# Transposes inside the first output projection, and three projections as one list of GEMM steps

### Which function is being tuned?

```
x1 = x + o_fox @ w_out1                       # after the FoX attention
c, kr = latent(rms_norm(x1, g_kv) @ w_dkv)    # 512 + 64 columns, shared latent and rotary key
proj = rms_norm(x1, g_mla) @ w_mla            # 512 columns of query latent, 2048 of gates
q = rms_norm(proj[:, :512], g_qa) @ w_uq      # 16 heads of 128 + 64, then norm and rotation
kn, v = expand(c, w_ukv)                      # per head
y = x1 + (mla_attention(q, kn, kr, v) * silu(gate)) @ w_out2
```

### What does the change do?

Transpose jobs 0 to 14 of x1 (the first 12 of 16 column tiles) are done in the last step of block c, after the unit that read the same k-tiles for the last time, in banks 5 to 7; five jobs are left behind the step. The first two units of the latent's weights are loaded in that step and the first is split there. The squares of the last quarter of x1, and the wait for its store, move to the start of the next block. Blocks d and e become one: the eight query steps stand in pairs between the gate steps. The query weights have one raw buffer where they had two. The cached latent is loaded near the end of the block, not at its start, and the first weights of block f are loaded and split at the end of this block.

```diff
@@ -1238,6 +1236,9 @@
                 for n in range(N):
                     for u in left[n]:
                         self.load_next(sp, n, u)
+                        if self.ahead and n == N - 1 and u == 4:
+                            for m in range(2):
+                                self.ahead.load(sp, 0, m)
...
+                        if n == N - 1 and u:
+                            F.act_unit(act_, u - 1)
...
+                    elif self.ahead:
+                        self.ahead.make_hi(act_, 0, 0)
...
-                F.act_step(act_, N - 1)
...
+                        if n == N - 1:
+                            F.pe_unit(pe, u)
...
-        self.T = Transposer(c, "c", self.x1, K.act, K.ident, KT)
+        self.T = Transposer(c, "c", self.x1, K.act, K.ident, KT, banks=(5, 6), smp_banks=(7,))
...
-        sp.wait_ge(self.stored.sem, 8 * 16)
+        pass
...
+    def part(self, u):
+
+        a = 5 * (u // 2)
+        return slice(0, 0) if u >= 6 else slice(a + 2, a + 5) if u % 2 else slice(a, a + 2)
...
-        self.T.pe(pe)
+        self.T.pe(pe, slice(15, None))
...
-    Gd = Gemm(c, "d", d["w_dkv"], 2, KT // UK, UK, 288, 2, K.act, K.g_kv, place)
-    Gm = Gemm(c, "m", d["w_mla"], 5, KT // UK, UK, 512, 2, K.act, K.g_mla, place)
-    U = KT // UK
+    at0 = S.base
+    place = c.packer(at0)
+    wide = c.packer(c.Y + 18432)
+    Gm = Gemm(c, "m", d["w_mla"], 5, KT // UK, UK, 512, 2, K.act, K.g_mla, place, wplace=wide)
+    assert place.cur[0] == S.gate_at and wide.cur[0] <= c.Y + 34816
+    gate = place("d_gate", [P, TT, 512])
+    lat_lo = place("d_lo", [NEW, 512])
+    pc = c.at("d_pc", [P, LT, PAST], F32, at0)
+    Ge = Gemm(c, "e", d["w_uq"], HEADS // 2, LT // UK, UK, 2 * BR, 1, S.ql, K.g_qa, place)
...
+    seq = [(Gd, 0), (Gd, 1), (Gm, 0), (Gm, 1), (Ge, 0), (Ge, 1), (Gm, 2), (Ge, 2), (Ge, 3), (Gm, 3), (Ge, 4), (Ge, 5),
+           (Gm, 4), (Ge, 6), (Ge, 7)]
...
+            sp.wait_ge(fin.stored.sem, 8 * 16)
+            sp.wait_ge(fin.squared.sem, 4 * TT)
             for u in range(2):
                 Gm.load(sp, 0, u)
-            for i, G, n, u in flat:
-                m = n * U + u + 2
-                if m < G.steps * U:
-                    G.load(sp, m // U, m % U)
-                if i == 2 and u == 4:
-
-                    sp.wait_ge(normed.sem, 1)
-                    sp.dma_start(d["out_ckv"][:, 0:NT, :], raw[:, 0:NT, 0:LAT]).then_inc(out.sem, 16)
-                    sp.dma_start(d["out_ckv"][0:NEW, SM, :], raw[0:NEW, SM, 0:LAT]).then_inc(out.sem, 16)
-                    sp.wait_ge(kr_done.sem, 1)
-                    sp.dma_start(d["out_kr"][:, 0:NT, :], kr[:, 0:NT, :]).then_inc(out.sem, 16)
-                    sp.dma_start(d["out_kr"][0:NEW, SM, :], kr[0:NEW, SM, :]).then_inc(out.sem, 16)
-                if i >= 4 and u == 2:
-                    store_gate(sp, i - 4)
-            store_gate(sp, 3)
-            sp.wait_ge(out.sem, 64)
-
+            for dst, name in ((S.g_ckv, "g_ckv"), (S.gkr, "g_kr"), (S.gqr, "g_qr"), (S.gkn, "g_kn"), (S.gqn, "g_qn"),
+                              (S.cos, "cos"), (S.sin, "sin"), (pkr, "cache_kr")):
+                sp.dma_start(dst[:], d[name]).then_inc(loads.sem, 16)
+            for G, n in seq:
+                for u in range(G.units):
+                    m = n * G.units + u + G.raws
+                    if m < G.steps * G.units:
+                        G.load(sp, m // G.units, m % G.units)
...
+                    if (G, n, u) == (Gm, 1, 4):
+                        Ge.load(sp, 0, 0)
+                    if G is Ge and n % 2 == 0 and u == 1:
+                        store_gate(sp, n // 2)
+                    if G is Gm and n >= 2 and u == 1:
+                        store_queries(sp, 2 * n - 4)
+                    if G is Gm and n >= 2 and u == 6:
+                        store_queries(sp, 2 * n - 3)
+                    if (G, n, u) == (Ge, 6, 0):
+                        Gm.w_lo.wait(sp, 4, U)
+                        sp.dma_start(pc[:], d["cache_ckv"]).then_inc(pc_in.sem, 16)
+            g_out.wait(sp, 3, 2)
+            Gf.load(sp, 0, 0)
...
+            fin.act_step(act_, 3)
...
+                nxt, m = seq[j + 1] if j + 1 < len(seq) else (Gf, 0)
+                if nxt is not Gf:
+                    nxt.make_hi(act_, m, 0)
+                take(G, n)
+            Gf.make_hi(act_, 0, 0)
...
+                if G is Ge and n % 2:
+                    dve_scale(dve, n - 1)
+            Gf.make_lo(dve, 0, 0)
...
+            for j, (G, n) in enumerate(seq):
+                last, m = seq[j - 1] if j else (None, 0)
+                for u in range(G.units):
+                    G.w_lo.wait(pe, n, u + 1)
+                    if (G, n, u) == (Ge, 0, 0):
+                        pe.wait_ge(Tq.lo_out.sem, len(Tq.jobs()))
                     for t in range(TT):
-                        if u == 0 and not first:
-
-                            took.wait(pe, h - 1, t + 1) if t < SM else took_smp.wait(pe, h - 1, 1)
-                        G.multiply(pe, h, u, t)
-            run(pe, body)
+                        if u == 0 and last is Ge:
+                            e_took.wait(pe, m, t + 1) if t < SM else e_took_smp.wait(pe, m, 1)
+                        elif u == 0 and last is Gm and m:
+                            gated.wait(pe, m - 1, t + 1)
+                        elif u == 0 and last:
+                            took.wait(pe, j - 1, t + 1) if t < SM else took_smp.wait(pe, j - 1, 1)
+                        G.multiply(pe, n, u, t)
...
-    G = Gemm(c, "e", d["w_uq"], N, 2, 2, W2, 2, S.ql, K.g_qa, place)
...
-            G.load(sp, 0, 0)
...
+        S = Shared(c)
+        Gd = Gemm(c, "d", dram["w_dkv"], 2, KT // UK, UK, 288, 2, K.act, K.g_kv, c.packer(S.late_at))
+        proj.ahead = Gd
         proj.block()
-        S = Shared(c)
-        gates_stored = block_d(c, K, S)
-        c.old, c.used = c.used, []
-        tail = block_e(c, K, S, gates_stored)
-        c.release_old(keep=gates_stored)
-        block_g(c, K, block_f(c, K, S, tail))
+        c.release_old()
+        Gf = Gemm(c, "f", dram["w_ukv"], HEADS, 1, LT, 2 * HD, 1, (None, None, None), None, c.packer(S.gate_at), slots=1)
+        Gf.used = Gf.done
+        tail = block_de(c, K, S, proj.finish, Gd, Gf)
+        block_g(c, K, block_f(c, K, S, Gf, tail))
...
```

More of the change, by code:

```diff
@@ L141, in clear_old, with release_old, __init__ @@
             eng.sem_clear(range(a, b))
-    def release_old(self, keep):
+    def release_old(self):
         for h in self.old:
-            if h is not keep.sem:
-                self.nc.release_semaphore(h)
+            self.nc.release_semaphore(h)
 class Gemm:
-    def __init__(self, c, tag, src, steps_, units, kk, n, raw, act, gain, place, slots=2):
+    def __init__(self, c, tag, src, steps_, units, kk, n, raw, act, gain, place, slots=2, wplace=None):
         self.slots = slots
@@ L260, in views, with pe @@
         return src, self.smp[:, ks[0]:ks[0] + 4, 0:NEW], self.smp[:, ks[0]:ks[0] + 4, NEW:2 * NEW]
-    def pe(self, eng):
-        for i, b, ks, s, prev in self.jobs():
+    def pe(self, eng, part=slice(None)):
+        for i, b, ks, s, prev in self.jobs()[part]:
             if prev is not None:
@@ L274, in pe, with act @@
             op.then_inc(self.turned.sem, 1)
-    def act(self, eng):
-        for i, b, ks, s, _ in self.jobs():
+    def act(self, eng, part=slice(None)):
+        for i, b, ks, s, _ in self.jobs()[part]:
             src, hi, lo = self.views(b, ks, s)
@@ L280, in act, with dve @@
             eng.activation(hi, src, ACT.Copy).then_inc(self.hi_out.sem, 1)
-    def dve(self, eng):
-        for i, b, ks, s, _ in self.jobs():
+    def dve(self, eng, part=slice(None)):
+        for i, b, ks, s, _ in self.jobs()[part]:
             src, hi, lo = self.views(b, ks, s)
@@ L1473, in block_d @@
     g_out = s("d_g_out", 2, 16)
[L1475 to L1477 removed]
+    e_init, e_took, e_took_lo, e_took_smp = s("e_init"), s("e_took", NT), s("e_took_lo"), s("e_took_smp")
+    e_sqd, e_sums, e_var, e_rst = s("e_sqd"), s("e_sums"), s("e_var", 2), s("e_rst")
+    sc, e_prods, done = s("e_scaled", 2), s("e_prods"), s("e_turned", credit=1)
+    e_out = s("e_out", 2, 16, credit=1)
@@ new lines, in store_queries, with root, rotate_queries @@
+    def store_queries(sp, g):
+        sc.wait(sp, g, 2)
+        done.wait(sp, g, 1)
+        for j in range(2):
+            sp.dma_start(d["queries"][2 * g + j], q[:, j, :, :]).then_inc(e_out.sem, 16)
+    def root(pool, g):
+        e_var.wait(pool, g, 2)
+        pool.tensor_tensor(e_rstd[:], e_ss[:], e_half[:], ALU.pow).then_inc(e_rst.sem, 1)
+    def rotate_queries(pool, g):
+        sc.wait(pool, g, 2)
+        e_out.wait(pool, g - 1, 2)
+        x = flat(e_raw[g % 2][:])[:, :, HD:]
+        for i, a in enumerate((0, H2, H2, 0)):
+            op = pool.tensor_tensor(flat(e_rt[:, i, :, :, :]), x[:, :, a:a + H2], flat(tab[:, i, :, :, :]), ALU.mult)
+        op.then_inc(e_prods.sem, 1)
```

(201 more changed lines are left out.)

404 lines of the change are left out of this document (153 added, 251 removed).

### What does the profiler show before the change?

One profiled execution on the slowest core, in us unless ns is written; L12 is line 12 of the kernel. 1 busy time (PEld: TensorE's weight loads), 2 busy tenths in 40 slices (PEclk: granted clock), 3 DMA queues, 4 the chain that ended last, 5 costly groups with the idle time before them and its releaser, 6 DMA issues. The chain is left out here.

```text
span 2335.0 us, 33484 instructions
## 1 busy us (share of the span) xinstructions
PE 2228.4 (95%) x11777; PEld 1899.0 (81%) x11777; DVE 1135.4 (49%) x2619; ACT 914.8 (39%) x1953; POOL 219.3 (9%) x234
## 2 busy tenths in 40 slices
PE   8999999999999999999998999989699999998998
PEld 6888888888888888778878878868688999886887
DVE  5554444544454444452332433325577777774222
ACT  5444444444444444432232332324345455543111
POOL 0100000000000000000000000005721111100000
PEclk9999999999999999999999999999999999998999
DMA  4323333333333323224324223333321111103331
GB/s 170 107 97 105 100 100 105 104 97 105 98 103 98 96 97 105 96 74 156 123 85 124 96 72 102 102 99 102 130 71 59 45 53 45 59 28 131 127 126 68
DMA packets 106111, 225.21 MB, mean 96 GB/s; under 512 B 10385, under 2 KB 45457, under 8 KB 105921
## 3 DMA queue, kind: packets, MB, share of 16 engines
q1 hardware_dynamic: 106048, 224.35, 29.9%
HBM read 191.42 MB, written 32.89 MB: 96 GB/s over the span
## 5 line engine op out<-in xcount | busy, mean ns | idle before, releaser
L216 PE MATMUL bank<-b_whi,x_hi 128*128 128x512 f32 x1024 | 405.1, 396 | 10.7 <-DVE b_wlo L199 10.7
L216 PE MATMUL bank<-b_whi,x_lo 128*128 128x512 f32 x1024 | 400.6, 391 | 0.0
L216 PE MATMUL bank<-b_wlo,x_hi 128*128 128x512 f32 x1024 | 400.4, 391 | 0.0
L199 DVE SCALAR_TENSOR_TENSOR b_wlo<-b_raw,g_fox,b_whi 128x512 fp32r<-128x512 f32 x256 | 180.9, 748 | 146.4 <-ACT b_whi L186 145.9
L186 ACT ACTIVATE b_whi<-b_raw,g_fox 128x512 fp32r<-128x512 f32 x256 | 170.6, 715 | 164.2 <-PE bank L216 142.4
L216 PEld LDWEIGHTS bank<-b_whi,x_hi 128*128 128x128 f32 x1024 | 192.8, 188 | 47.7 <-DVE b_wlo L199 10.9
L216 PEld LDWEIGHTS bank<-b_whi,x_lo 128*128 128x128 f32 x1024 | 192.6, 188 | 41.5
L216 PEld LDWEIGHTS bank<-b_wlo,x_hi 128*128 128x128 f32 x1024 | 192.8, 188 | 36.0
L216 PE MATMUL bank<-m_whi,x_hi 128*128 128x512 f32 x320 | 125.6, 393 | 0.8 <-DVE m_wlo L199 0.8
L216 PE MATMUL bank<-m_wlo,x_hi 128*128 128x512 f32 x320 | 125.2, 391 | 0.0
L216 PE MATMUL bank<-m_whi,x_lo 128*128 128x512 f32 x320 | 125.0, 391 | 0.0
(11 more groups left out here) (467 smaller groups left out, 5008.2 us busy)
## 6 DMA issues: line engine op xcount, KB each, us to landing
b_raw<-w_fox SPq DMA_DIRECT2D x128, 512.0 KB, 3.5
m_raw<-w_mla SPq DMA_DIRECT2D x40, 512.0 KB, 3.4
c_raw<-w_out SPq DMA_DIRECT2D x32, 512.0 KB, 3.5
g_raw<-w_out SPq DMA_DIRECT2D x32, 512.0 KB, 3.6
f_raw<-w_ukv SPq DMA_DIRECT2D x16, 512.0 KB, 3.5
queries<-e_q SPq DMA_DIRECT2D x16, 480.0 KB, 3.3
f_q<-queries SPq DMA_DIRECT2D x16, 480.0 KB, 3.3
e_raw<-w_uq SPq DMA_DIRECT2D x16, 384.0 KB, 3.4
```

Source lines behind the costliest of these rows:

```text
L199: op = eng.scalar_tensor_tensor(lo[:, k, :], raw[:, k, :], self.gain[:, K:K + 1], hi32[:, k, :], ALU.mult, ALU.subtract)
L216: op = eng.matmul(out, a, w[:, k, :], start=(first and k == 0 and i == 0), stop=(last and k == self.kk - 1 and i == len(pairs) - 1))
```

### What were the times without the change?

| | |
|---|---|
| median of 3 runs | 2337.19 us (2335.77 to 2338.96) |
| profiled execution | 2336.79 us, span 2335.0 us |
| TensorE busy | 2228.4 us (95%) |
| VectorE, ScalarE, GpSimd busy | 1135.4, 914.8, 219.3 us |
| transfers | 225.21 MB, mean 96 GB/s |

### What happened to the run time?

Change in run time: -1.1%.

The changed kernel takes 2312.86 us (median of 4 runs, 2312.39 to 2313.27) against 2337.93 us before (4 runs), a ratio of 0.9894 with an interval of 0.9881 to 0.9906. Its profiled span is 2310.6 us, 24.4 us less. TensorE's busy time hardly moves (2228.4 to 2231.6 us): what went is waiting.

The account below looks back on a forecast made before the run. TensorE was taken to bound these blocks, with only its idle time between blocks and slow restarts to win. Terms 12 + 2 + 7 + 3 = 24 us gave about 2313 us, range 2299 to 2325.

Parts of the forecast that it names:

- the gap between the gate steps and the query steps: Block d to e: TensorE's 12.0 us wait for the first query weights goes, with some 2 us of slow restart.
- the gap ahead of block f: Block e to f: of TensorE's 12.3 us wait an estimated 5 us stays, so about 7 us is won.
- between the first output projection and the latent: Block c to d: start some 12 us earlier, mostly eaten by moved transposes (about 5 us) and a stall; 3 us net.
- nothing inside the query steps: Query steps: one raw buffer, load and split about 6 us against matmuls about 5, keeps as much waiting; nothing gained.
- slow restart: At the first query steps: 127 matmuls took 25 us at clock 0.89; some 2 us of this goes.
- The stall that was foreseen ahead of the latent's third unit: Start of the latent: third unit loads behind some 2.2 MB at 191 GB/s, 12 us, so TensorE stalls after two units.
- The strongest way to the other side: Single raw buffer costs 2 us in each of 16 query units and the latent's stall eats its gain: near 2342 us.

### Why the total was right though only one of its four terms held

The forecast was 2313 us, in four terms: 14 us for the gap between the gate steps and the query steps, 7 us for the gap ahead of block f (the attention), 3 us between the first output projection and the latent, and nothing inside the query steps. The measured time is 2312.86 us. The runs show that errors cancelled: that the two numbers agree is luck.

**The main cause.** The kernel is faster by 25 us because the query expansion now starts without a gap and stands in pairs between gate steps. With everything else kept and the steps put in a row, gates first and queries after, it took 2328.38 us: 15.5 us of the gain belong to the order (14.7 by the ratios to the kernel before), and the remaining 8.3 us (2336.66 us for the kernel before, timed beside it) to the joined block with its early loads; the two differ from 25 us in sum by what the kernel before varies between sets of runs (2336.66 to 2337.93 us). With a second weight buffer in the row it took 2325.49 us, so that the order, at two buffers in the row, is still worth 12.6 us.

**The gap between gate and query steps: right.** It was priced at 12.0 us of waiting and 2 us of slow restart. The gap is gone, in the row too. So is the slow restart: the first 20 us of the query steps held 98 matmuls at a granted clock of 0.86 before, and 118 at 1.00 in the row with two buffers. The 8.3 us of the row are less than 14 because its single weight buffer costs 2.9 us and its steps are slower than those of before (98.3 us for eight with two buffers, 95.7 before).

**Inside the query steps, "nothing gained": wrong.** This step failed. It saw 7.3 us of waits there besides the first, took them for waits for weights, and reckoned that one buffer, at 6 us for load and split against 5 us of matmuls, would keep them. For a row the size was right: with one buffer and the steps in a row a unit took 6.2 us, and ScalarE waited 41.8 us for the loads. What the step had wrong is the cause of the waits before the change and what gate steps in between do to them. The waits of before did name the weights (e_wlo, the low half of the query weights), but behind them ScalarE stood before the banks until GpSimd had rotated the queries of two steps earlier: 24.5 us of such waits before, 32.6 us in the row with two buffers, none in the changed kernel. GpSimd's root (3.5 us), VectorE's scaling (2.3 us) and the rotation (6.4 us) follow one another and take 12.3 us per step, more than the step needs on TensorE: the first two interleaved steps took 20.6 us (1413.2 to 1433.8), 10.3 us each. Two query steps fit the two buffers that hold the rows, and the gate step behind them gives both chains time to catch up. TensorE's waits inside the query steps fell from 10.4 us (7.3 for weights, 3.1 for banks) to 4.7 us, which is the most that the single buffer can cost there; the interleaved order with two buffers was not run. That GpSimd's chain is the cause in a row with two buffers rests on its pace and on ScalarE's waits in the trace, not on a run that shortens it.

The Trainium skill ("GPSIMD Engine Reference", section 8, "Key points") says that VectorE is structurally about twice as fast at elementwise work. The traces agree where GpSimd was at its fastest: at the start of block f a rotation's subtraction of 128x320 takes 0.88 us on GpSimd and a product of 128x640 takes 0.82 us on VectorE, about 2.1 times the time for an element. In the row the same subtraction took 1.28 us.

**The gap ahead of block f, 7 us: its own size right, its worth wrong.** From the start of the last query matmul TensorE does start 5.0 us later and not 12.6. But with the first weights of that block prepared inside the block again, which took 5.1 us of this back, the time was 2312.34 us, the same. The first keys wait for their root on GpSimd, which first does a rotation, a root and another rotation left over from the queries: 18.7 us from the block's first matmul to the first keys now, 15.0 us before. With that root taken ahead of the last rotation the first keys came after 14.3 us, TensorE's wait for them fell from 5.2 to 0.4 us, and the time fell to 2308.68 us.

**Between the first projection and the latent, 3 us: mis-sized, and its transposes worth nothing.** The forecast let the latent start 12 us earlier because only five transpose jobs are left behind the projection, less 5 us for the moved ones. The moved transposes cost the projection's last step 7.4 us: TensorE was busy for all of that step's last 56.1 us before the change, so they take their time from its matmuls, and the last transpose ends at 1228.1 us where it ended at 1227.3 before. The latent starts 5.4 us earlier, and it does so (1228.9 us) with all transposes put back behind the step too; that kernel took 2313.02 us, the same. The 5.4 us belong to the latent's first weights, which are loaded and split ahead: before, TensorE stood 7.5 us for them behind the transposes.

The stall that was foreseen ahead of the latent's third unit came, 4.6 us long. It had been reckoned from 12 us of transfers at 191 GB/s. The unit's weights were there 13.1 us after the block's start, which is close, but made up otherwise: the load was issued only after 8.2 us, of which 3.3 are a wait for the squares, and the transfers ran at 310 to 320 GB/s (1234 to 1240). The matmuls before the stall ran at a granted clock of 0.50 and then 1.00, and the clock fell again behind it, to 0.57 in the first 5 us (1245 to 1250); the third unit took 5.9 us where the second took 3.7. At the first gate step 0.9 us are left of the 3. With the third and fourth unit loaded first it took 2308.12 us, 4.7 us less, so the place of that load, behind the wait for store and squares and behind the other loads, is the cause of the stall. The Trainium skill ("TensorE: Matmul & The Clock Gate", "What's actually happening") has the same two levels, 1.2 and 2.4 GHz; the 0.50 and 1.00 of these windows agree.

**Sum.** Foreseen: 14 + 0 + 7 + 3 = 24 us. From the traces: 0.9 us ahead of the gate steps; 22.3 us from the first gate matmul to the last query matmul (373.9 to 351.6); 7.6 us at the start of block f, of which 6.4 us were lost again: 24.4 us. Of the 22.3 us, 14 were foreseen, so the term put at nothing was worth about 8 us (an estimate that takes the gap and restart as priced), and it made up for the 6 us that the term of block f and the 2 us that the term of the latent lack.

Of the 6.4 us, 3.7 us are the later first keys. The other 2.7 us lie behind them: 0.5 us up to the second head's keys, with the clock at 0.83 in the 15 us behind the first keys (1.00 before), 1.5 us over the fourteen heads that follow (25.99 us from one head's keys to the next, 25.90 before) and 0.7 us behind the last head's keys. With the weights of block f prepared inside it the heads are as far apart (25.98 us); the cause stays open.

The strongest way to the other side was put at 2342 us, and its terms do not give that: 2 us in each of 16 units are 32 us, less the 21 us of the two gaps, and 2337 + 11 is 2348 us. Only with the 7.3 us of old waits taken off as well does it come to 2341 us.

### What carries over to other kernels?

A wait that names the weights can have another engine's chain behind it: before pricing a buffer, look at what the engine that makes the weights waited for, and compare the slowest chain per step with the matmuls per step. Here there were two, GpSimd's and that of load and split, within 0.2 us of each other, so that taking one away alone gave only 3 us. Steps whose side work is longer than their matmuls are best set between steps with little side work. An earlier start of the main engine is worth only what the next chain it meets lets through; here GpSimd's leftover work took it back, and moving one small root ahead of a rotation gave 3 to 4 us. Work moved into a stretch where the main engine is busy throughout, as the transposes were, costs there what it saves behind it.

### What did the runs show of the hardware?

GpSimd's power of a 128x20 tile took 3.5 us (4.0 us at times between gate steps), and of a 128x4 tile 1.0 us. Its rotation took 5.1 us at the start of block f (3.4 + 0.9 + 0.9) but 6.4 us in the row of query steps (4.0 + 1.3 + 1.2) for the same shapes; what slows it there was not isolated. A stall of 3.1 us ahead of the latent's third unit left the granted clock at 1.00 before the change (1245 to 1250); one of 4.6 us, in the changed kernel, had 0.57 behind it in the same window.
